# A decoder layer pair: top-k in two key halves on all partitions, late feature tiles in another bank, a double item moved, outputs copied ahead of scaling

## The chip, the cores and the metric

One core of a Trainium2 chip runs the whole kernel as one program. The metric is the device time of one execution in microseconds. The kernel before was run three times.

## What is computed

Two decoder layers over 256 prompt tokens and 8 samples of 8 new tokens, each sample with 1024 cached keys. In each layer one wide projection feeds three kinds of attention: A (six heads, three dilated windows), B (six heads; an indexer scores all keys and each query attends only to its best ones), C (four heads, the difference of two softmax maps). An output projection and a squared-ReLU MLP follow, each with a normalisation. The choice of keys in B is this part:

```python
score = einsum('bth,bths->bts', wi * H_IDX ** -0.5, relu(dots))
score = where(arange(L) <= q_pos, score, -inf)
_, sel = lax.top_k(score, topk)
```

For the samples `topk` is 256 of 1032 keys; for the prompt it is 64 of 256. As softmax does not depend on the order of the chosen keys, a mask that adds -1e30 to the others does the same.

## The kernel before

Five engines run five programs that are written out by hand and meet through semaphores. A layer has a projection stage (`PROJ`), an attention stage, the output projection, and the MLP. Weight tiles of 512 KB come through a ring of four buffers on SyncE's queue.

**Attention stage.** It has 16 units. Unit n is sample n % 8; units 0 to 7 hold the heads of A and the first half of C, units 8 to 15 those of B and the second half of C (`Unit`). Beside them run 16 items: prompt heads, with four maps in items 0, 1, 8 and 9 (C) and two in the others. `SLOTS` (L186) says which items a unit's step carries: one in units 0 to 12, two (13 and 14) in unit 13, one in unit 14.

**TensorE's order in a unit** (the loop over `UNIT[:-1]`): `turn` transposes the exponentials into banks 3 and 4; `logits` of the next unit go to banks 0 to 2; `item_turn` transposes the item before into bank 7; `item_logits` scores this one into banks 5 and 6; `values` multiplies by the cached values into bank 3; `item_outputs`; in units 0 to 6 half of a late feature tile (`MID`, eight matmuls of 320 columns into bank 5, L1362), `turn_out` of the unit's output, and the other half. These late tiles are eight feature tiles (`LATE`) that only the B units and later items need; the matmuls wait until VectorE has read the item's logits from bank 5 (`i_logit`), and ScalarE copies the result out (`feature`, L828).

**VectorE's order**: `read_logits` (L1723: add the bias, take the maximum over 1032 keys); `item_read` (the same for the item's maps, L1787); `read_outputs` (L1760 to L1764); `item_scale` (L1798 on: divide the item's exponentials by their sums, after ScalarE has made them); `place_outputs` (L1774) and `item_out` (L1816), which copy to `oT` and free banks 3 and 7; then rounds of the sample top-k. In units 8 on `turned_unit` and `turned_item` copy the transposes out of the banks, which ScalarE does in units 0 to 7 (there `turned_unit` at L923 also frees bank 4).

**Sample top-k.** 64 queries lie on 64 partitions with 1032 scores each (`work`). A round (`take8`) finds the eight largest (L1672) and overwrites them with -3e38 (L1674). 32 rounds take 256. Rounds start in the projection stage (18 in layer 0, 20 in layer 1, `early`); the rest is spread over units 0 to 6. After unit 6 the mask `sel` is made (L1877) and `sel_set` raised; TensorE waits for it at the head of the logits of unit 8, the first B unit, and adds the mask by matmuls with `selB` (L1253). The prompt's top-k (`prompt_take8`, L1711, L1714) takes one round in each of units 2 to 9, and its mask `psel` is wanted by item 10.

**SyncE's order.** Keys and values have two buffers each. In the step of unit n the queue waits for the logits of unit n+1 (`u_s`) and issues the keys of unit n+3; issues a late tile; waits for the outputs of unit n (`u_o`) and issues the values of unit n+2. For B units ScalarE issues the C keys and half of the C values, 8 and 4 DMAs, between its exponentials. At the end come the output projection's first four tiles (`MIXOUT`). In the last unit TensorE runs two of them over the finished heads (`mix_out`, L1355) before the last values.

A few lines that tell the order best:

```python
                    slots = SLOTS[u.n]
                    turn(u)
                    logits(UNIT[u.n + 1])
                    if slots[0]:
                        item_turn(slots[0] - 1)
                    item_logits(slots[0])
                    values(u)
                    if slots[0]:
                        item_outputs(slots[0] - 1)
```

## Time and profile before

| | us |
|---|---|
| median of three runs (lowest, highest) | 1401.47 (1400.32, 1403.46) |
| the profiled execution | 1395.17 |
| its span, first to last instruction | 1393.4 |
| TensorE busy, VectorE busy, ScalarE busy in the span | 1291.4, 549.8, 257.9 |

Times in the profile are microseconds from the span's start. A busy TensorE is not TensorE at its peak, as matmuls are pipelined; so each stage is read by which wait ends last in it. The attention stages lie at about 186 to 401 us (layer 0) and 859 to 1071 us (layer 1).

### The profile page before, as it was taken

What the parts mean: (1) busy time and instruction counts of PE and PEld (TensorE: products, weight loads), DVE (VectorE), ACT (ScalarE), POOL (GpSimd) and SP (SyncE); (2) the same over time, 40 slices, a digit from 0 to 9 for tenths busy, and PEclk for the clock granted to TensorE, in tenths of its full rate; (3) what the DMA queues carried; (4) which work ended last, traced back from release to release, by engine and by line L of the source; (5) the groups of instructions that cost most, each with busy time, mean ns of one, the idle gap of its engine ahead of it and who ended that gap; (6) DMA issues with size and microseconds to landing.
All of it is one profiled execution on the core that took longest, in us unless ns stands there. A gap on an engine that the chain in (4) does not pass through costs nothing.

```text
span 1393.4 us, 23104 instructions
## 1 busy us (share of the span) xinstructions
PE 1291.4 (93%) x8038; PEld 814.3 (58%) x8038; DVE 549.8 (39%) x1416; ACT 257.9 (19%) x647; POOL 60.2 (4%) x265
## 2 busy tenths in 40 slices
PE   5989898978899999999999999998889999999998
PEld 2534356645565666666666444665556667767775
DVE  1103688876554101011112079787756411100113
ACT  0111123322213111000003212433211311100001
POOL 1000000000001000000001000000000100000000
PEclk8999999999899999999999999999989999999999
DMA  9988879999943768887863686999994466675653
GB/s 357 227 278 261 287 261 375 345 293 346 308 151 113 273 241 289 302 298 255 331 219 137 211 303 218 326 371 331 347 351 170 143 240 213 217 285 211 211 211 136
DMA packets 189566, 363.80 MB, mean 261 GB/s; under 512 B 22912, under 2 KB 140360, under 8 KB 187786
## 3 DMA queue, kind: packets, MB, share of 16 engines
q1 hardware_dynamic: 155040, 345.62, 71.3%
q10 hardware_dynamic: 34410, 16.70, 5.0%
q8 instruction: 64, 1.05, 0.3%
q14 instruction: 52, 0.43, 0.1%
HBM read 354.17 MB, written 58.40 MB: 296 GB/s over the span
## 4 chain that ended last, share of the span: by engine, by line
PE 70%; DVE 8%; SPq 7%; DMA 5%; DVEq 4%; issue 3%; ACT 2%; ACTq 0%
PE psf L1055 22%; PE psf L1489 20%; SPq L519 6%; PE psf L1355 4%; PE psf L1401 3%; DMA ring<-in_tiles 3%; DVEq L1675 3%; PE psf L1072 3%; DVE m L1672 3%; PE psf L1472 3%; PE psf L1102 1%; PE psf L1290 1%; PE psf L1247 1%; PE psf L1362 1%; PE psf L1134 1%
## 5 line engine op out<-in xcount | busy, mean ns | idle before, releaser
L1055 PE MATMUL psf<-hT,ring 128*128 128x320 f32 x1184 | 328.0, 436 | 0.9 <-DMA ring<-in_tiles 0.6
L1055 PEld LDWEIGHTS psf<-hT,ring 128*128 128x128 f32 x1184 | 223.6, 191 | 109.1 <-issue 11.5
L1489 PE MATMUL psf<-big,ring 128*128 128x320 f32 x1024 | 278.9, 433 | 2.3 <-DVE big L1908 2.1
L1489 PEld LDWEIGHTS psf<-big,ring 128*128 128x128 f32 x1024 | 193.5, 190 | 88.6 <-issue 5.6
L1908 DVE TENSOR_TENSOR big<-sq 128x320 f32<-128x320 f32 x64 | 31.5, 492 | 246.4 <-ACT sq L1024 246.1
L1587 DVE TENSOR_SCALAR rstd<-psf,adaT 128x256 f32<-128x256 f32 x32 | 15.4, 482 | 247.9 <-PE psf L1489 233.1
L1362 PE MATMUL psf<-hT,ring 128*128 128x320 f32 x224 | 68.7, 450 | 12.5 <-DVE nmxi L1792 12.5
L1672 DVE MAX8 m<-workbuf 64x8 f32<-64x1032 f32 x64 | 78.5, 1227 | 3.6
L1247 PE MATMUL psf<-big,qs 128*32 128x512 f32 x512 | 71.2, 645 | 7.1 <-DVE sel L1877 7.1
L1674 DVE MATCH_REPLACE8 workbuf<-m,workbuf 64x1032 f32<-64x1032 f32 x64 | 77.4, 1209 | 0.0
L982 ACT ACTIVATE sq<-xT 128x320 f32<-128x320 f32 x32 | 15.0, 470 | 319.7 <-DVE xT L1591 319.7
L1355 PE MATMUL psf<-oT,ring 128*128 128x320 f32 x256 | 71.6, 435 | 2.2 <-DVE oT L1774 1.0
L1290 PE MATMUL psf<-big,ptbuf 128*32 128x128 f32 x2048 | 65.0, 281 | 7.9 <-DMA big<-in_pool_cv 7.9
L1024 ACT ACTIVATE sq<-psf 128x320 f32<-128x320 f32 x64 | 28.0, 437 | 236.9 <-PE psf L1055 224.1
L1290 PEld LDWEIGHTS psf<-big,ptbuf 128*32 128x32 f32 x2048 | 56.1, 112 | 14.4 <-issue 12.5
L1072 PE MATMUL psf<-ring,cz 128*32 128x512 f32 x336 | 50.6, 631 | 14.4 <-DVE cz L1523 8.7
L1355 PEld LDWEIGHTS psf<-oT,ring 128*128 128x128 f32 x256 | 47.8, 190 | 23.5 <-DVE xT L1591 1.8
L1401 PE MATMUL psf<-ring,hT 128*128 128x512 f32 x128 | 60.9, 620 | 0.0
L1534 DVE TENSOR_REDUCE adaT<-psf 128x36 f32<-128x144 f32 x24 | 7.3, 305 | 131.5 <-PE psf L1082 130.9
L1362 PEld LDWEIGHTS psf<-hT,ring 128*128 128x128 f32 x224 | 41.1, 194 | 29.5 <-DVE nmxi L1792 15.4
L828 ACT ACTIVATE zT<-psf,zscale 128x320 f32<-128x320 f32 x40 | 20.7, 528 | 159.1 <-PE psf L1055 67.8
L1723 DVE CUSTOM_DVE_ANT_0 S<-psf,sbias 128x1032 f32<-128x1032 f32 x32 | 39.4, 1231 | 25.7 <-PE psf L1253 18.3
(192 smaller groups left out, 1254.0 us busy)
## 6 DMA issues: line engine op xcount, KB each, us to landing
ring<-in_tiles SPq DMA_DIRECT2D x272, 512.0 KB, 4.6
big<-in_cache_a SPq DMA_DIRECT2D x64, 768.0 KB, 7.6
out_cache_a<-in_cache_a SPq DMA_DIRECT2D x64, 768.0 KB, 5.9
big<-in_pool_bk SPq DMA_DIRECT2D x128, 192.0 KB, 4.8
big<-in_pool_bv SPq DMA_DIRECT2D x128, 192.0 KB, 6.1
big<-in_pool_cv SPq DMA_DIRECT2D x192, 64.0 KB, 5.8
big<-in_pool_ck SPq DMA_DIRECT2D x128, 64.0 KB, 4.3
big<-in_pool_ck ACTq DMA_DIRECT2D x128, 64.0 KB, 5.2
```

Source lines behind the costliest of these rows:

```text
L519: sp.dma_start(dst[:, j, :], pool[ds(at[j] + l * N_PHYS, 1), :, w0:w0 + dst.shape[2]] .rearrange("o p w -> (o p) w")).then_inc(signal, 16)
L1055: ins = pe.matmul(ps[:, 0:T], ring[:, s, k, :], rhs[:, k, :], start=k == 0, stop=k == KD - 1)
L1072: ins = pe.matmul(bank[3][G * g:G * g + G, :], cz[:, c, :], wide(tile, kk), start=c < 4, stop=c >= 4)
L1247: ins = pe.matmul(psf[G * c:G * c + G, 512 * q:512 * q + w], qs[:, u.s, G * c:G * c + G], rhs, start=True, stop=not masked)
L1290: ins = pe.matmul(bank[3][G * c:G * c + G, 0:P], lhs, rhs, start=j == 0, stop=j == NPG)
L1355: ins = pe.matmul(wo_bank(m)[:, 0:T], ring[:, s, k, :], oT[:, AT_O[k], :], start=k == 0, stop=k == KD - 1)
L1362: ins = pe.matmul(ps[:, 0:T], ring[:, s, k, :], hT[:, k, :], start=k == 0, stop=k == KD - 1)
L1401: ins = pe.matmul(bank[v_bank(g, tt)], hT[:, 2 * s + kk, P * tt:P * tt + P], wide(ring[:, slot], kk), start=first, stop=last)
L1472: ins = pe.matmul(up_bank(m)[:, 0:T], spare[m][:, k, :], hT[:, k, :], start=k == 0, stop=k == KD - 1)
L1489: ins = pe.matmul(bank[6 + m % 2][:, 0:T], ring[:, s, k, :], uT[:, KD * q + k, :], start=q + k == 0, stop=q == 3 and k == KD - 1)
L1672: dve.max(m8[0:TS, 0, :], work)
L1674: dve.match_replace(work, m8[0:TS, 0, :], work, TAKEN)
```

## The change

`work` becomes 128 x 520: the low 64 partitions hold keys 0 to 511 of each query (and a pad of -3e38), the high 64 keys 512 to 1031. A copy of the scores is kept (`scores`). Each half takes its own 256 largest in 32 rounds, kept in order in `ranks`. `rank()` compares each half's list with the other's read backwards and finds for each half the least score that belongs to the common 256 (`bound`), and how many that equal it do. `select()` makes the mask from the scores with it, by a running sum for the ties. `selB` is loaded twice, and the mask's matmuls read the half that holds their keys.

In units 0 to 6 the late tile is eight matmuls in a row, into bank 4, behind the next unit's logits and ahead of the item and the values; it waits for ScalarE's copy of bank 4 (`u_tset`), and the next `turn` waits for the tile's copy. The item's logits follow the values. On VectorE each such unit scales the item of the unit before, right behind the read; outputs are read and placed, then the item is read. Sample rounds go up to five a unit (two ahead of the outputs, three behind the item), so that all are done in unit 2; `rank()` and `select()` stand in unit 3, the prompt's rounds in units 4 and 5 (five and three). From unit 7 on, `place_outputs` and `item_out` come ahead of `item_scale`. The double item (now 11 and 12) goes from unit 13 to unit 11.

```diff
+HALF = PAST // 2
+WIDTH = HALF + NT
...
-SLOTS = [*([n] for n in range(13)), [13, 14], [15], [ITEMS]]
+SLOTS = [*([n] for n in range(11)), [11, 12], [13], [14], [15], [ITEMS]]
...
-        workbuf = sb("workbuf", [P, L])
-        work = workbuf[0:TS, :]
+        workbuf = sb("workbuf", [P, 2 * WIDTH])
+        work, scores = workbuf[:, 0:WIDTH], workbuf[:, WIDTH:2 * WIDTH]
+        low, high = slice(0, TS), slice(TS, P)
...
-        sel = sb("sel", [P, L], BF16)
+        sel = sb("sel", [P, WIDTH], BF16)
+        ranks = sb("ranks", [P, TOPK_S])
+        bound = sb("bound", [P, 2])
...
         def late_bank(i):
-            return bank[5 if i else 3]
+            return bank[4 if i else 3]
...
                 at = None
                 for u in UNIT:
                     slots = SLOTS[u.n]
+                    late = u.n + 1 < len(LATE)
                     if not u.second:
                         turned_unit(u)
                         if slots[0]:
+                            exp_item(slots[0] - 1)
+                        if slots[0] and not late:
                             turned_item(slots[0] - 1)
                     if u.n + 1 < UNITS:
                         exp_unit(UNIT[u.n + 1])
-                    if slots[0] < ITEMS:
+                    if late:
+                        feature(LATE[u.n + 1], late_bank(u.n + 1))
+                        if slots[0]:
+                            turned_item(slots[0] - 1)
+                    elif slots[0] < ITEMS:
                         exp_item(slots[0])
                     was = at
                     if NB <= u.n + 3 < UNITS:
                         load_c_values(UNIT[u.n + 2], was)
                     for k in slots[1:]:
                         exp_item(k)
-                    if u.n + 1 < len(LATE):
-                        feature(LATE[u.n + 1], late_bank(u.n + 1))
                 root(0)
                 root(1)
...
                                 ins.then_inc(u_s.sem, 1)
                         if u.second:
                             for c in range(3):
-                                ins = pe.matmul(psf[G * c:G * c + G, 512 * q:512 * q + w], selB[:, u.b, :],
-                                                sel[:, 512 * q:512 * q + w], start=False, stop=True)
+                                half, at = (low, 0) if q == 0 else (high, HALF * (q - 1))
+                                ins = pe.matmul(psf[G * c:G * c + G, 512 * q:512 * q + w], selB[half, u.b, :],
+                                                sel[half, at:at + w], start=False, stop=True)
                                 if q == 2:
                                     ins.then_inc(u_s.sem, 1)
...
                     pe.wait_ge(u_exp.sem, u_exp.done(l, u.n))
                     pe.wait_ge(u_tset.sem, u_tset.free(l, u.n))
+                    if 0 < u.n < len(LATE):
+                        pe.wait_ge(z_set.sem, z_set.done(l, MADE_AT[LATE[u.n]]))
                     pe.sem_inc(passed, 1)
                     z0 = TS - NT - NT * u.b
                     for j in range(NPG // 2, NPG):
                     qt, g, w, maps = item(n)
                     pe.wait_ge(i_logit.sem, i_logit.free(l, n))
-                    if n < len(LATE):
-                        pe.wait_ge(z_set.sem, z_set.done(l, MADE_AT[LATE[n]]))
                     for m in range(maps):
                         if m == 2:
...
                     slots = SLOTS[u.n]
                     turn(u)
                     logits(UNIT[u.n + 1])
+                    if u.n + 1 < len(LATE):
+                        pe.wait_ge(u_tset.sem, u_tset.done(l, u.n))
+                        chunk(MID[l][u.n + 1], late_bank(u.n + 1), hT)
                     if slots[0]:
                         item_turn(slots[0] - 1)
-                    item_logits(slots[0])
+                    if u.n + 1 >= len(LATE):
+                        item_logits(slots[0])
                     values(u)
                     if slots[0]:
                         item_outputs(slots[0] - 1)
                     if u.n + 1 < len(LATE):
-                        pe.wait_ge(i_logit.sem, i_logit.done(l, slots[0]))
-                        late = MID[l][u.n + 1]
-                        part_of_chunk(late, late_bank(u.n + 1), range(KD // 2))
-                        turn_out(u)
-                        part_of_chunk(late, late_bank(u.n + 1), range(KD // 2, KD)).then_inc(tile_used, 1)
-                    else:
-                        turn_out(u)
+                        item_logits(slots[0])
+                    turn_out(u)
                     for k in slots[1:]:
                         item_turn(k - 1)
                         item_logits(k)
...
                 dve.drain()
                 scaled(5, 6, 7)
-            def take8():
-                dve.max(m8[0:TS, 0, :], work)
-                dve.drain()
-                dve.match_replace(work, m8[0:TS, 0, :], work, TAKEN)
-                dve.drain()
+            def take8(taken):
+                eight = ranks[:, 8 * taken:8 * taken + 8]
+                dve.max(eight, work)
+                dve.drain()
+                dve.match_replace(work, eight, work, TAKEN)
+                dve.drain()
+            def rank():
+                other, holds, n = work[:, 0:TOPK_S], work[:, TOPK_S:2 * TOPK_S], TOPK_S
+                for half, its in ((low, high), (high, low)):
+                    last = ranks[its, n - 1:n]
+                    dve.tensor_copy(other[half, :], bass.AP(last.tensor, last.offset, [list(last.ap[0]), [-1, n]]))
+                dve.drain()
+                dve.tensor_tensor(holds[low, :], ranks[low, :], other[low, :], ALU.is_ge)
+                dve.tensor_tensor(holds[high, :], ranks[high, :], other[high, :], ALU.is_gt)
+                dve.drain()
+                dve.tensor_scalar(other, holds, 0.5, -TAKEN, ALU.is_lt, ALU.mult)
+                dve.drain()
+                dve.tensor_tensor_reduce(out=other, in0=other, in1=ranks[:], scale=1.0, scalar=-TAKEN, op0=ALU.add,
+                                         op1=ALU.min, accum_out=bound[:, 0:1])
+                dve.drain()
+                dve.scalar_tensor_tensor(holds, ranks[:], bound[:, 0:1], holds, ALU.is_equal, ALU.mult)
+                dve.drain()
+                dve.tensor_reduce(bound[:, 1:2], holds, AX_X, ALU.add)
+            def select():
+                dve.tensor_scalar(sel[:], scores, bound[:, 0:1], None, ALU.is_equal)
+                dve.drain()
+                dve.tensor_tensor_scan(work, sel[:], sel[:], 0.0, ALU.add, ALU.max)
+                dve.drain()
+                dve.scalar_tensor_tensor(work, work, bound[:, 1:2], sel[:], ALU.is_le, ALU.mult)
+                dve.drain()
+                dve.scalar_tensor_tensor(work, scores, bound[:, 0:1], work, ALU.is_gt, ALU.add)
+                dve.drain()
+                dve.tensor_scalar(sel[:], work, 0.5, FAR, ALU.is_lt, ALU.mult).then_inc(sel_set.sem, 1)
             for l in range(DEPTH):
                     if made == START[l] + PAIRS:
                         dve.wait_ge(sc_sum.sem, sc_sum.done(l, 0))
-                        for q in range(2):
-                            dve.tensor_copy(work[:, 512 * q:512 * q + 512], bank[2][64 * q:64 * q + 64, :])
-                        dve.tensor_tensor(work[:, PAST:L], bank[7][0:TS, 256:256 + NT], smask[:], ALU.add
+                        dve.memset(work[low, HALF:WIDTH], TAKEN)
+                        dve.tensor_copy(work[:, 0:HALF], bank[2])
+                        dve.tensor_tensor(work[high, HALF:WIDTH], bank[7][0:TS, 256:256 + NT], smask[:], ALU.add
                                           ).then_inc(sc_copied.sem, 1)
                         dve.drain()
+                        dve.tensor_copy(scores, work)
                     for k in dots_behind(l, made):
                         weigh(k)
                     if turned is not None:
...
                     read_logits(UNIT[n + 1])
                     if u.second:
                         turned_item(slots[0] - 1)
+                    elif n:
+                        item_scale(n - 1)
+                    if n + 1 < len(LATE):
+                        upto = min(TOPK_S // 8, early + 5 * n + 2)
+                        while taken < upto:
+                            take8(taken)
+                            taken += 1
+                        if n == 3:
+                            rank()
+                        if n in (4, 5):
+                            prompt_take8()
+                            prompt_take8()
+                        read_outputs(u)
+                        if n:
+                            item_out(n - 1)
+                        place_outputs(u)
+                        item_read(n)
+                        upto = min(TOPK_S // 8, early + 5 * n + 5)
+                        while taken < upto:
+                            take8(taken)
+                            taken += 1
+                        if n == 3:
+                            select()
+                        if n == 4:
+                            prompt_take8()
+                            prompt_take8()
+                            prompt_take8()
+                        if n == 5:
+                            prompt_take8()
+                            dve.tensor_scalar(psel[:], psc[:], TAKEN / 2, FAR, ALU.is_gt, ALU.mult
+                                              ).then_inc(psel_set.sem, 1)
+                        continue
                     item_read(slots[0])
                     read_outputs(u)
+                    place_outputs(u)
+                    item_out(slots[0] - 1)
                     item_scale(slots[0])
-                    if n + 1 >= len(LATE):
-                        place_outputs(u)
-                    if slots[0]:
-                        item_out(slots[0] - 1)
-                    if n + 1 < len(LATE):
-                        place_outputs(u)
                     for k in slots[1:]:
                         turned_item(k - 1)
                         item_read(k)
                         item_scale(k)
                         item_out(k - 1)
-                    upto = min(TOPK_S // 8, early + (TOPK_S // 8 - early) * (n + 1) // (NB - 1))
-                    while taken < upto:
-                        take8()
-                        taken += 1
-                    if n == NB - 2:
-                        dve.tensor_scalar(sel[0:TS, :], work, TAKEN / 2, FAR, ALU.is_gt, ALU.mult
-                                          ).then_inc(sel_set.sem, 1)
-                    if 2 <= n < 2 + TOPK_P // 8:
-                        prompt_take8()
-                    if n == 1 + TOPK_P // 8:
-                        dve.tensor_scalar(psel[:], psc[:], TAKEN / 2, FAR, ALU.is_gt, ALU.mult).then_inc(psel_set.sem, 1)
                 turned_unit(UNIT[-1])
                 turned_item(ITEMS - 1)
                 dve.drain()
```

## Rows read from the trace of the kernel before

**Rows 1.** Windows: stretch, length, busy PE, PEld, DVE, ACT, POOL, clock, DMA share, GB/s.
```profile
186.00:291.00 105.00, 93.95 (x1025) 61.67 (x1023) 87.32 (x227) 38.88 (x111) 9.06 (x48) 0.98 0.96 329
291.00:379.50 88.50, 73.29 (x1020) 45.27 (x1021) 58.03 (x212) 24.10 (x78) 6.61 (x36) 0.90 1.04 334
379.50:401.00 21.50, 20.65 (x152) 14.43 (x151) 11.72 (x27) 1.05 (x2) 0.00 (x0) 1.00 0.28 99
```

**Rows 2.** Windows: first half of layer 0, from one unit's read to the next.
```profile
236.86:249.75 12.89, 11.17 (x140) 7.64 (x135) 11.02 (x31) 4.87 (x13) 1.14 (x6) 1.00 1.06 374
...
262.28:276.41 14.13, 12.61 (x131) 8.33 (x123) 11.02 (x30) 4.87 (x13) 1.14 (x6) 0.88 0.98 321
276.41:290.89 14.48, 10.20 (x108) 6.72 (x100) 11.22 (x31) 3.94 (x12) 0.09 (x1) 1.00 0.92 279
sum 92.58, PE 81.78 PEld 54.89 DVE 75.84 ACT 33.72 POOL 7.69; mean PE 11.68 PEld 7.84 DVE 10.83 ACT 4.82 POOL 1.10
```

**Rows 3.** Lines by form: TensorE, 186 to 300 us, layer 0's first half.
```profile
L1362 PE MATMUL psf<-hT,ring 128*128 128x320 f32 x112 | 35.1, 458 | 7.1 <-DVE nmxi L1792 7.1
L1247 PE MATMUL psf<-big,qs 128*32 128x512 f32 x144 | 17.7, 598 | 3.6 <-DVE sel L1877 3.6
```

**Rows 4.** Timeline: SyncE's queue around the halves' border and at the stages' ends.
```profile
279.55 3.99 SPq L519 DMA_DIRECT2D big<-in_pool_bv  x8
283.74 2.25 SPq L519 DMA_DIRECT2D big<-in_pool_cv  x4
290.85 4.51 SPq L519 DMA_DIRECT2D big<-in_pool_bk  x8
...
369.27 1.85 SPq L493 DMA_DIRECT2D ring<-in_tiles  x4
...
962.32 2.77 SPq L519 DMA_DIRECT2D big<-in_pool_bk  x5
...
1041.28 1.86 SPq L493 DMA_DIRECT2D ring<-in_tiles  x4
```

**Rows 5.** Timeline: TensorE in units 12 to 15, layer 0, then layer 1.
```profile
346.78 2.74 PE L1290 MATMUL psf<-big,ptbuf 128*32 128x128 f32 x64 [2.20 <-DMA big<-in_pool_cv]
...
363.09 0.43 PE L1297 MATMUL psf<-turnO,osb 128*128 128x64 f32 x2 [0.71 <-DVE osb L1764]
...
368.83 1.12 PE L1266 MATMUL psf<-ident,S 128*128 128x128 f32 x4
...
381.31 3.40 PE L1355 MATMUL psf<-oT,ring 128*128 128x320 f32 x12
...
1034.09 0.43 PE L1297 MATMUL psf<-turnO,osb 128*128 128x64 f32 x2 [0.71 <-DVE osb L1764]
...
1038.77 1.12 PE L1266 MATMUL psf<-ident,S 128*128 128x128 f32 x4
...
1050.84 3.40 PE L1355 MATMUL psf<-oT,ring 128*128 128x320 f32 x12
```

**Rows 6.** Lines by form: VectorE, 186 to 300 us, layer 0's first half.
```profile
L1672 DVE MAX8 m<-workbuf 64x8 f32<-64x1032 f32 x18 | 22.1, 1227 | 1.0
L1674 DVE MATCH_REPLACE8 workbuf<-m,workbuf 64x1032 f32<-64x1032 f32 x18 | 21.8, 1210 | 0.0
L1723 DVE CUSTOM_DVE_ANT_0 S<-psf,sbias 128x1032 f32<-128x1032 f32 x10 | 12.3, 1231 | 4.8 <-issue 1.8 <-PE psf L1253 1.6 <-PE psf L1247 1.5
...
L1711 DVE MAX8 m<-psc 128x8 f32<-128x256 f32 x6 | 2.4, 408 | 0.0
...
L1877 DVE TENSOR_SCALAR sel<-workbuf 64x1032 bf16<-64x1032 f32 x1 | 0.7, 691 | 0.1
```

**Rows 7.** Timeline: VectorE, a reciprocal behind the attention stage of layer 0.
```profile
396.78 2.15 DVE L1828 RECIPROCAL sq<-sq 128x320 f32<-128x320 f32 x1 [0.31 <-ACT sq L947]
```

**Rows 8.** DMA issues: around 369.3 us, then around 1041.3 us.
```profile
ring<-in_tiles SPq DMA_DIRECT2D x1, 512.0 KB, 6.8
...
ring<-in_tiles SPq DMA_DIRECT2D x1, 512.0 KB, 5.4
```

More of the change, by code:

```diff
@@ L414, in program @@
         consts = [(ident16[:], a["ident16"]), (onesd[:], a["onesd"]), (oneshd[:], a["oneshd"]),
-                  (rep[:], a["rep"]), (tmask[:], a["tmask"]), (selB[0:TS], a["selB"]),
+                  (rep[:], a["rep"]), (tmask[:], a["tmask"]), (selB[0:TS], a["selB"]), (selB[TS:P], a["selB"]),
                   (turnO[3 * G:, 6 * NT:], a["sumC"][0:G, 0:2 * NT]), (cmask[:], a["cmask"]), (smask[:], a["smask"])]
@@ L1355, in mix_out @@
                         ins = pe.matmul(wo_bank(m)[:, 0:T], ring[:, s, k, :], oT[:, AT_O[k], :], start=k == 0, stop=k == KD - 1)
-                    return ins
-                def part_of_chunk(t, ps, ks):
-                    s = slot_of(t)
-                    for k in ks:
-                        ins = pe.matmul(ps[:, 0:T], ring[:, s, k, :], hT[:, k, :], start=k == 0, stop=k == KD - 1)
                     return ins
@@ L1857, in _ @@
                         turned_item(slots[0] - 1)
+                    elif n:
[17 more added lines that the diff above has]
+                        while taken < upto:
+                            take8(taken)
+                            taken += 1
[10 more added lines that the diff above has]
+                        continue
                     item_read(slots[0])
                     read_outputs(u)
+                    place_outputs(u)
+                    item_out(slots[0] - 1)
                     item_scale(slots[0])
-                    if n + 1 >= len(LATE):
-                        place_outputs(u)
-                    if slots[0]:
-                        item_out(slots[0] - 1)
-                    if n + 1 < len(LATE):
-                        place_outputs(u)
                     for k in slots[1:]:
```

1 line of the change is left out of this document (removed).

## The prediction

> **What bounds the kernel now.** I read the stretches first [rows 1]. Each layer has an attention stage of about 190 us: eight units (one sample each) of heads A and C, then eight of heads B and C. In the first half VectorE is busy 87.3 of 105 us and the DMA engines' share is 0.96; in the second VectorE falls to 58.0 of 88.5 and the DMA share is 1.04. TensorE's 70 to 90% is spread over waits and is no bound of its own. So the halves have different limits: VectorE with the DMA engines close behind, then the DMA engines.
>
> Next the first half unit by unit [rows 2]. Seven units take 92.58 us, VectorE working 75.84 of them, the rest short waits inside its own order. The last two windows are the ones to look at: 14.1 and 14.5 us, DMA share 0.98 and 0.92, 321 and 279 GB/s. There something other than bytes ends the step. TensorE's groups name it [rows 3]: the first B logits (L1247) wait 3.6 us for the selection mask, and the late tile (L1362) waits 7.1 us in seven units for the item's maximum, because it goes into the bank that the item's logits have just left.
>
> Then SyncE's queue [rows 4]. Keys of unit n+3 are issued when the logits of unit n+1 are out, values of n+2 when the outputs of n are. Between 286.0 and 290.85 the queue stands idle; from 290.85 to 371.1 it issues almost without pause, and in layer 1 from 962.32 to 1043.1. Whatever moves 290.85 and 962.32 moves the second half; whatever makes TensorE faster inside that half is mostly hidden.
>
> Last the end of the stage [rows 5]. Values of unit 12 wait 2.2 us for their DMA in layer 0. After the outputs of unit 13 (363.52, 1034.52) the second item of the slot is turned and scored before unit 14 may be turned (368.83, 1038.77). Nothing of the DMA's is late there: a chain of TensorE, VectorE and ScalarE runs to the output projection at 381.31 and 1050.84.
>
> **The change, part by part.** *Top-k in halves.* Each round looks at 520 columns on 128 partitions instead of 1032 on 64. From the 256- and 1032-column searches [rows 6] a column costs (1227-408)/776 = 1.055 ns, so 520 columns cost 408+264*1.055 = 0.69 us; the replacing, 1210 ns for 1032 columns, comes to 0.68 alike. A round was 1.23+1.21 us and 0.22 of value load and gaps, 2.66; it becomes 1.6. There are 32 rounds a layer; 18 (layer 0) and 20 (layer 1) lie beside the projections, where TensorE waits for no round: worth nothing there. Of the 14 and 12 others the saving is 14.8 and 12.7 us of VectorE. Four rounds follow the first unit's read and now end before the second unit's logits do: that read starts about 0.5 us earlier.
>
> *What comes in.* rank() is nine instructions of 256 columns, at about 0.4 us each (a search of 256 takes 0.41), some 3.5 us. select() is five on 520 columns: two at 0.4, by the old mask's 0.69 for 1032, and two at 0.7; with gaps 2.5 us, and the scan. No row shows a scan. Below, it is a one-pass operation, 0.7 us; above, the slowest row per element, a reciprocal of 2.15 us for 320 columns [rows 7], would make it 3.5. I take 0.7, as a search is the nearest row. The Trainium skill (DVE: opcode table, instruction layouts, handler registers and perf-mode slots, section Datapath and trigger behaviour) says that the built-in scan runs at half throughput; no row here shows one, and by it the scan would be an estimated 1.3 us and the sum the same. It is the same because unit 4's late tile covers select(): VectorE has some 2.5 us to spare there; at 3.5 us it would cost about 1 us a layer. Prompt rounds, 1.4 to 1.5 us each by the same slope, go from one a unit in units 2 to 9 to five in unit 4 and three in unit 5; the second half loses them, where they were hidden.
>
> *Where the rounds stand.* VectorE runs in order. Units 0 and 1 of both layers, and unit 2 of layer 0, hold five, five and four rounds. After a unit's outputs are placed, TensorE needs 0.6 us to finish the turn and 2.2 for the next logits (L1247: 17.7 us in nine units, and the eight new keys) [rows 3], while VectorE reads the item (1 to 1.6 us) and does three rounds (4.8 us). The 1.2 us read (L1723) then starts 3 us or more late, the item's scaling behind it, and TensorE, done with the late tile (35.1/7 = 5 us), waits some 2 us in the item's turn with the values queued behind. Walked through like this, layer 0's units come to 14.9, 15.4, 12.8, 12.2, 13.4, 10.9 and 11.4 us: 91 instead of 92.6. Layer 1 gives 90 instead of 90.4.
>
> *Late tile.* It no longer waits for the item's maximum (7.1 us saved), nor do the second-half logits wait for the mask (3.6 us). But it now stands ahead of the values, so values' buffers come free 5 us later in each unit. SyncE feels that: V of unit 8 is issued when unit 6's outputs are out, about 283.7 instead of 279.55, and its 6.2 us of issues with the page numbers end near 290.4, just where keys of unit 10 were issued before (290.85). In layer 1 the same walk gives 963.2 for 962.32. So the mask's wait is gone, and the load that it held up is held by the queue ahead of it. **First half: -0.4 and +0.9 us.** Both ends: with VectorE's rounds hidden altogether it would be -5 a layer; if three units run slow (below), +8.
>
> *Double item to unit 11.* The piece from the outputs of unit 13 to the turn of unit 14 leaves the end: 368.83-363.52 = 5.3 us and 1038.77-1034.52 = 4.25 us. What is late next is the output projection's first tile. It is issued at 369.27 and 1041.28 behind the last values on SyncE's queue and lands 6.8 and 5.4 us later [rows 4, 8]: 376.1 and 1046.7. The chain would be there at 376.0 and 1046.6. So **-5.2 and -4.1 us**, nothing more unless the queue moves too. In unit 11 the piece must hide before the wait for unit 12's values. It costs more there, because ScalarE issues twelve DMAs (6 us at the 0.5 that SyncE's take) ahead of the second exponential. Unit 12's values then start some 2 us after 346.78, and unit 13's have their own later DMA to wait for.
>
> *Outputs ahead of scaling* frees the unit's bank 1 to 2 us sooner in units 7 to 14, under the DMA bound: 0. The pad's memset, copies and the second mask row group lie beside the projections: 0.
>
> **Sum**: -0.4+0.9-5.2-4.1 = -8.8 us. The profiled execution took 1395.17 us (span 1393.4), so 1386.4; it lies 6.3 us under the median of the runs, 1401.47, and the same difference there gives **1392.7 us**. About 0.2% (2.8 us) is what a measurement of this kernel can tell from no change.
>
> **Rivals.** *The first half gains as well.* For it: two idle stretches go, and the walk has only three crowded units; if TensorE's and VectorE's waits overlap better than I have them, keys of unit 10 go out 4 to 5 us earlier in each layer and the tile at the end with them. 1401.47-8.8-9 = 1384. Chance 0.22.
>
> *The bytes decide.* For it: shares of 1.04 and more. Then the tail's gain is given back, as the loads end no earlier and unit 11's detour costs the queue 3 us a layer: about 1400. Against it: after 379.5 the DMA engines' share falls to 0.28 while the chain still runs. A page's rule points this way: the Trainium skill (DMA: Bandwidth & Descriptors, Specifications) puts the HBM limit per core at about 358 GB/s. The trace does not agree as a ceiling: 321 GB/s stands in a unit window and SyncE's idle time beside it. Chance 0.15.
>
> *Slower.* One mechanism: TensorE's waits in the crowded units bring its granted clock down. Before, one such unit (262.28 to 276.41) shows a granted 0.88, a mix of the 2.4 and 1.2 GHz levels, after a wait ahead of its late tile, and takes 1.4 us more than the mean. Now tile and values both follow such a wait: I price 2.8 us a unit, three units a layer, 16.8 us: 1392.7+16.8 = 1409.5. It decides once keys of unit 10 are issued over 5 us later than now. Against it: the other six of the seven windows, of which one stands there, show a granted 1.00 [rows 2]. Chance 0.13.
>
> That the change does not do what it says is excluded by the code: the rounds do shrink.
>
> **How the numbers follow.** Forecast 0.50, the others 0.22, 0.15 and 0.13. Faster by over 0.2% is the forecast and the first rival, 0.72, plus 0.02 of the byte case: 0.74. Within: the rest of the byte case, 0.13. Slower: 0.13. The range takes in the first rival (1384) and the byte case (1400 and a run's spread): 1384 to 1402, leaving out the slower case and a little below.
>
> **What would show it.** MAX8 rows of 0.69 us and 32 rounds a layer; no wait of L1247 for the mask; no late tile waiting for the item's maximum; a scan of 0.7 to 1.3 us with nobody waiting for it; units 0 and 1 longer than before, units 5 and 6 shorter; keys of unit 10 within 1 us of 290.85 and 962.32; the projection's first matmul waiting for its tile near 376 and 1047. I am wrong if those keys move by over 2 us, or if unit 12's values start over 4 us late.

## The result, and the profile after

The changed kernel took 1398.99 us (median of 20 runs, 1393.4 to 1408.59) against 1403.23 of the kernel before in the same rounds: ratio 0.9968, 95% interval 0.9954 to 0.9982. A second timing of it gave 1.0004 (0.9986 to 1.0022). So the gain is 4.2 us in the first timing, half of the forecast 8.8, and none that can be told from zero in the second. Its profiled execution took 1398.59 us (span 1396.8). That of the kernel before, 1395.17, lies under all 20 timed runs of that kernel, so the two traces tell where time moved; how much it is, the ratios tell.

Windows over the first half, the second half and the end of layer 0's stage, columns as in [rows 1]:

```profile
186.64:292.21 105.57, 99.49 (x1025) 61.57 (x1021) 77.20 (x256) 36.91 (x106) 10.29 (x49) 0.95 0.94 317
292.21:380.00 87.79, 77.51 (x1027) 45.50 (x1028) 55.53 (x197) 25.30 (x83) 6.68 (x36) 0.90 1.08 343
```

VectorE (third pair) gave up 10 us of the first half, 77.20 for 87.32, and the half is no shorter. Unit by unit, to be held against [rows 2]:

```profile
198.86:213.33 14.47, 14.27 (x144) 9.46 (x143) 10.74 (x33) 4.82 (x16) 2.17 (x12) 1.00 0.91 310
213.33:231.13 17.80, 15.75 (x134) 9.13 (x133) 13.08 (x41) 5.51 (x17) 1.13 (x6) 0.71 0.92 296
231.13:243.50 12.37, 10.91 (x137) 7.03 (x136) 11.05 (x33) 4.54 (x13) 0.76 (x4) 1.00 0.90 305
243.50:255.84 12.34, 12.23 (x137) 7.93 (x136) 11.03 (x32) 4.54 (x13) 2.03 (x5) 1.00 1.02 359
255.84:268.73 12.89, 12.45 (x143) 8.14 (x142) 11.00 (x49) 4.42 (x13) 1.81 (x10) 1.00 1.04 360
268.73:278.60 9.87, 9.24 (x125) 5.58 (x124) 8.77 (x38) 3.78 (x11) 0.09 (x1) 1.00 1.06 364
278.60:292.21 13.61, 12.59 (x148) 7.62 (x147) 4.36 (x19) 4.17 (x13) 1.13 (x7) 1.00 1.09 353
sum 93.35, PE 87.44 PEld 54.90 DVE 70.04 ACT 31.79 POOL 9.12; mean PE 12.49 PEld 7.84 DVE 10.01 ACT 4.54 POOL 1.30
```

The sum is 93.35, before 92.58. Unit 1 stands out by length and by its granted clock of 0.71, unit 6 (the last row) by 13.6 us in which VectorE works 4.4 and TensorE 12.6. The lines of TensorE by form (186 to 300 us) answer to [rows 3]:

```profile
L1066 PE MATMUL psf<-hT,ring 128*128 128x320 f32 x128 | 36.5, 438 | 0.1
L1258 PE MATMUL psf<-big,qs 128*32 128x512 f32 x132 | 17.4, 638 | 0.0
L1347 PE MATMUL psf<-ident,S 128*128 128x128 f32 x20 | 3.9, 301 | 6.1 <-DVE S L1846 3.3 <-DVE S L1841 2.8
```

The late tile and the mask are waited for no longer (0.1 and 0.0, before 7.1 and 3.6). In their place the item's turn waits 6.1 us for VectorE's scaling. TensorE's timeline shows where, in unit 1 and at unit 7:

```profile
209.80 4.58 PE L1066 MATMUL psf<-hT,ring 128*128 128x320 f32 x16
216.34 0.44 PE L1347 MATMUL psf<-ident,S 128*128 128x128 f32 x2 [1.96 <-DVE S L1846]
216.71 2.67 PE L1305 MATMUL psf<-big,ptbuf 128*32 128x128 f32 x64
...
225.52 3.14 PE L1258 MATMUL psf<-big,qs 128*32 128x512 f32 x16
...
294.37 0.69 PE L1347 MATMUL psf<-ident,S 128*128 128x128 f32 x2 [2.44 <-DVE S L1841]
294.98 1.23 PE L1332 MATMUL psf<-zT 64*128 64x256 f32 x4
296.14 3.64 PE L1305 MATMUL psf<-big,ptbuf 128*32 128x128 f32 x64
```

Behind the wait of 1.96 us the values take 2.67 us and the next logits 3.14; behind the wait of 2.44 the values take 3.64. Where the granted clock is 1.00 they take 1.95 and 1.92; from 294.98 to 300.13 it is 0.54. So the unit behind the seven, unit 7, takes 13.85 us, where the kernel before took 8.85 (its row second):

```profile
292.21:306.06 13.85, 10.96 (x129) 6.35 (x130) 6.83 (x24) 3.92 (x14) 1.12 (x7) 0.75 1.03 324
```

```profile
290.89:299.74 8.85, 7.77 (x131) 4.86 (x130) 7.49 (x27) 2.89 (x9) 1.25 (x7) 1.00 0.78 233
```

SyncE's queue, against [rows 4]:

```profile
285.70 4.38 SPq L525 DMA_DIRECT2D big<-in_pool_bv  x8
...
293.38 4.85 SPq L525 DMA_DIRECT2D big<-in_pool_bk  x8
300.27 0.81 SPq L525 DMA_DIRECT2D big<-in_pool_bv  x2
...
374.15 1.85 SPq L499 DMA_DIRECT2D ring<-in_tiles  x4
...
1047.32 1.85 SPq L499 DMA_DIRECT2D ring<-in_tiles  x4
```

Keys of unit 10 go out at 293.38 (before 290.85), values of unit 9 at 300.27 (before 295.46, the row behind those shown), the last tiles 4.9 and 6.0 us later than before. At the end of the stage:

```profile
337.34 3.55 PE L1305 MATMUL psf<-big,ptbuf 128*32 128x128 f32 x64 [0.72 <-DMA big<-in_pool_cv]
...
344.75 1.12 PE L1347 MATMUL psf<-ident,S 128*128 128x128 f32 x4 [1.99 <-DVE S L1841]
...
348.74 1.12 PE L1281 MATMUL psf<-ident,S 128*128 128x128 f32 x4
...
355.83 0.43 PE L1305 MATMUL psf<-big,ptbuf 128*32 128x128 f32 x8
...
381.71 3.40 PE L1367 MATMUL psf<-oT,ring 128*128 128x320 f32 x12
...
1054.20 3.40 PE L1367 MATMUL psf<-oT,ring 128*128 128x320 f32 x12
```

The double item stands open in unit 11, 342.75 to 348.74, and is gone from the end; the projection starts at 381.71, as before (381.31 in [rows 5]), and at 1054.20 (1050.84).

### The profile page after: what moved, and what is told of

It reads as the page before. It is cut to its first block, busy times and chain, and to the rows that moved or that the text cites. A ratio compares the mean times of both kernels' runs of the same rounds, so it can differ in the third digit from the quotient of the medians.

```text
span 1396.8 us, 23149 instructions
## 1 busy us (share of the span) xinstructions
PE 1305.9 (93%) x8038; PEld 811.5 (58%) x8038; DVE 494.5 (35%) x1444; ACT 256.3 (18%) x647; POOL 62.0 (4%) x265
## 4 chain that ended last, share of the span: by engine, by line
PE 75%; SPq 7%; DVE 5%; DMA 5%; issue 3%; DVEq 2%; ACTq 1%; ACT 1%
PE psf L1066 25%; PE psf L1493 19%; SPq L525 5%; PE psf L1305 5%; PE psf L1367 4%; DMA ring<-in_tiles 4%; PE psf L1406 4%; PE psf L1476 3%; PE psf L1083 2%; PE psf L1258 2%; PE psf L1145 1%; PE psf L1332 1%; PE psf L1401 1%; DMA big<-in_pool_cv 1%; PE psf L1171 1%
## 5 line engine op out<-in xcount | busy, mean ns | idle before, releaser
L1066 PE MATMUL psf<-hT,ring 128*128 128x320 f32 x1408 | 392.0, 436 | 2.0 <-DMA ring<-in_tiles 1.5
L1591 DVE TENSOR_SCALAR rstd<-psf,adaT 128x256 f32<-128x256 f32 x32 | 15.4, 482 | 247.8 <-PE psf L1493 232.6
L1305 PE MATMUL psf<-big,ptbuf 128*32 128x128 f32 x2048 | 72.4, 301 | 2.0 <-DMA big<-in_pool_cv 2.0
L1305 PEld LDWEIGHTS psf<-big,ptbuf 128*32 128x32 f32 x2048 | 62.4, 121 | 9.2 <-issue 7.8
L1258 PE MATMUL psf<-big,qs 128*32 128x512 f32 x512 | 66.1, 612 | 0.0
L1677 DVE MAX8 ranks<-workbuf 128x8 f32<-128x520 f32 x64 | 44.8, 700 | 3.7 <-issue 0.4
L1679 DVE MATCH_REPLACE8 workbuf<-ranks,workbuf 128x520 f32<-128x520 f32 x64 | 43.8, 684 | 0.3 <-issue 0.3
L1406 PEld LDWEIGHTS psf<-ring,hT 128*128 128x128 f32 x128 | 23.6, 194 | 30.2 <-issue 30.2
L880 ACT ACTIVATE znew<-S,nmx 128x8 f32<-128x8 f32 x32 | 9.6, 300 | 164.3 <-DVE nmx L1764 164.3
```

What stands on the lines that cost most here:

```text
L1066: ins = pe.matmul(ps[:, 0:T], ring[:, s, k, :], rhs[:, k, :], start=k == 0, stop=k == KD - 1)
L1258: ins = pe.matmul(psf[G * c:G * c + G, 512 * q:512 * q + w], qs[:, u.s, G * c:G * c + G], rhs, start=True, stop=not masked)
L1305: ins = pe.matmul(bank[3][G * c:G * c + G, 0:P], lhs, rhs, start=j == 0, stop=j == NPG)
L1406: ins = pe.matmul(bank[v_bank(g, tt)], hT[:, 2 * s + kk, P * tt:P * tt + P], wide(ring[:, slot], kk), start=first, stop=last)
L1677: dve.max(eight, work)
L1679: dve.match_replace(work, eight, work, TAKEN)
```

## The experiments

Each kernel was timed beside the kernel before. "Stage" is, in its one profiled execution, from the first unit's read to the first matmul of the output projection, layer 0 and layer 1; what lies outside these stages varied by up to 11.5 us between traces, 9 of them between two of one kernel (b_newslots and b_slots_again), and is left out by it.

| run | median us | ratio (95%) | stage, us |
|---|---|---|---|
| before | 1403.23 | | 195.2, 191.5 |
| b_again (one run) | 1397.55 | | 196.3, 190.3 |
| changed | 1398.99 | 0.9968 (0.9954 to 0.9982) | 195.1, 194.4 |
| a_again | 1402.15 | 1.0004 (0.9986 to 1.0022) | 197.6, 192.9 |
| a_oldslots | 1406.89 | 1.0032 (1.0015 to 1.0049) | 196.9, 198.8 |
| b_newslots | 1391.53 | 0.9915 (0.9894 to 0.9936) | 191.3, 189.4 |
| b_slots_again | 1387.92 | 0.9893 (0.9869 to 0.9917) | 193.3, 190.9 |
| unit7 | 1400.03 | 0.9975 (0.9953 to 0.9997) | 193.1, 195.7 |
| prompt_spread | 1405.14 | 1.001 (0.999 to 1.0031) | 200.5, 197.6 |
| four | 1396.75 | 0.9968 (0.9948 to 0.9988) | 196.2, 185.8 |
| spread | 1389.67 | 0.9912 (0.9883 to 0.994) | 191.2, 190.7 |
| s_again | 1391.77 | 0.9922 (0.9893 to 0.9951) | 190.3, 187.6 |
| spread_unit7 | 1390.15 | 0.9913 (0.9893 to 0.9934) | 189.1, 191.6 |
| s_oldout | 1396.51 | 0.9966 (0.9947 to 0.9984) | 192.1, 191.9 |
| values_first | 1389.65 | 0.9895 (0.9866 to 0.9925) | 185.6, 189.0 |
| halves_only | 1385.28 | 0.9872 (0.9838 to 0.9906) | 186.5, 185.1 |
| h_again | 1380.07 | 0.9847 (0.982 to 0.9873) | 183.5, 184.7 |
| h_outputs | 1388.94 | 0.9907 (0.9884 to 0.9931) | 184.5, 185.6 |
| h_outputs2 | 1384.32 | 0.9887 (0.9865 to 0.9909) | 186.1, 185.1 |
| h_crowded | 1408.43 | 1.0023 (1.0001 to 1.0045) | 196.7, 196.8 |

**Both kernels again, and the double item by itself.**

> The kernel before once more, for its profile alone. If its first profile was typical, keys of unit 10 go out at 290 to 291.5 us and 962 to 963.5 us after the span's start and the projection's tiles at 369 to 370 and 1041 to 1042; if that profile was merely a lucky one (its 1395.2 us lie under all of the 20 timed runs of it), these come 2 to 5 us later.

> The changed kernel once more: its ratio to the kernel before, 0.997 so far, and a second profile. Theory (first half given back): the 2.4 us wait in unit 7's item turn ahead of its values, the slow values behind it, and unit 1 of about 17.8 us all come again, and values of unit 9 go out near 300 us. Rival (one unlucky execution): units 1 and 7 within 1.5 us of their neighbours, values of unit 9 near 296, span about 5 us shorter.

In b_again keys of unit 10 go out at 292.15 and 964.33, 1.3 and 2.0 us later than in the first trace, the last tiles at 371.12 and 1043.61: the first trace was a little early. Part of this is the start of the stage itself. Counted from the stage's first read, the two traces of the kernel before have these keys at 104.8 and 105.3 us (layer 1: 103.0 and 103.1), those of the changed kernel at 106.7 and 106.1 (106.5 and 104.9).

In a_again the keys are at 289.89 and 967.21, the tiles at 374.02 and 1049.23. Values of unit 9 (297.47) only look early in layer 0: the stage began 2.8 us earlier, and they stand 113.65 us behind its first read, 113.63 in the first trace. The theory's wait in unit 7 came again, its 17.8 us in unit 1 did not; that unit took 15.29 us with this row:

```profile
210.51:225.80 15.29, 13.21 (x141) 8.00 (x139) 13.09 (x40) 5.52 (x17) 1.13 (x6) 1.00 1.02 351
225.80:239.49 13.69, 10.34 (x130) 6.92 (x130) 11.07 (x33) 4.53 (x13) 0.76 (x4) 0.88 0.83 284
```

That is the crowded unit at a granted 1.00: the lower clock was worth 17.80-15.29 = 2.5 us in the first trace. Here it fell one unit later (0.88), where 13.69 stand for 12.37.

```diff
-SLOTS = [*([n] for n in range(11)), [11, 12], [13], [14], [15], [ITEMS]]
+SLOTS = [*([n] for n in range(13)), [13, 14], [15], [ITEMS]]
```

> The changed kernel with the double item back in unit 13, all else as changed. Theory (the tail's chain set the end, and the move was worth about 9 us): 6 to 9 us slower than the changed kernel, so 1403 to 1408 us, ratio to before 1.000 to 1.004. Rival (bytes decide the end, the double item was hidden or its detour in unit 11 costs as much): within 2 us of the changed kernel.

> The kernel before with the double item moved to unit 11 and nothing else. Theory: the tail's chain gains 5.2 and 4.1 us, up to the landing of the last tiles, so 1394 to 1397 us, ratio 0.9935 to 0.996, faster than the whole change. Rival (bytes decide): 1401 to 1404, ratio 0.999 to 1.001.

> The kernel before with the double item moved to unit 11 once more, for a closer interval: 1390 to 1395 us; the prediction's own step (9.3 us) says 1394.

(The diff is that of a_oldslots; the other two are its reverse on the kernel before.) The double item is worth 4.7 us in the changed kernel (1406.89-1402.15, same chip; 6 to 9 were expected) and 11.6 and 15.9 in the kernel before (against 1403.17 and 1403.77 beside it). The one-part kernel beats the whole change, by 10.6 us on one chip (1402.15-1391.53): so much the other parts cost together. The rival of the bytes falls: nothing of the loads was touched. The stages of its two traces are only 2 to 5 us shorter in layer 0 and 2 at most in layer 1. But these two executions lie 6.4 and 4.3 us over their medians (1397.91 and 1392.25), and the two of the kernel before 8 and 5.6 under theirs; so these traces cannot show where the 12 to 16 us come from, and it stays open.

**The rounds' number in a unit.**

```diff
-                        upto = min(TOPK_S // 8, early + 5 * n + 2)
+                        upto = min(TOPK_S // 8, early + 3 * n + 1)
...
-                        upto = min(TOPK_S // 8, early + 5 * n + 5)
+                        upto = min(TOPK_S // 8, early + 3 * n + 3)
...
-                        if n == 3:
-                            rank()
+                        if n == 5:
+                            rank()
```

(spread; `select()` goes to unit 5 too, the prompt's rounds to units 2 to 8. In four, 4 stands for 5 and nothing else changes; in prompt_spread only the prompt's rounds move, to units 4 to 9.)

> The changed kernel with three rounds a unit in units 0 to 4 in place of five, the ranking and selection in unit 5, the prompt's rounds spread over units 2 to 8. Theory B (the crowding makes units 0 to 2 longer and lowers the granted clock there): units 0 and 1 of 14.5 and 15 to 18 us come to 12.5 to 13.5, the last unit's first-half read 3 to 5 us earlier in each layer, ratio 0.991 to 0.995. Rivals A and C: the time moves by under 2 us.

> The changed kernel with four rounds a unit in place of five, ranking and selection left in unit 3. Theory B (five rounds a unit are more than units 0 and 1 cover, and the granted clock falls behind the wait): about half to all of what spreading to three gained, unit 0 about 13.4 and unit 1 about 14 us at a granted 1.00, 1391 to 1397 us, ratio 0.992 to 0.996. Rival (what the spreading gained came from the prompt's rounds or the later ranking): units 0 and 1 shorter, but the time within 2 us of the changed kernel, 0.998 to 1.000.

> The changed kernel with the prompt's eight rounds spread over units 4 to 9 and the top-k rounds left at five a unit. Theory B: units 0 and 1 as they were, the time within 2 us of the changed kernel, ratio 0.997 to 1.001. Rival (the five and three prompt rounds of units 4 and 5 are what costs): 4 us or more faster, under 0.995.

Spread, layer 0's units 0 and 1, held against the rows of 14.47 and 17.80:

```profile
195.42:208.27 12.85, 12.66 (x138) 8.32 (x137) 7.81 (x26) 4.82 (x16) 2.00 (x11) 1.00 0.93 324
208.27:221.60 13.33, 12.86 (x140) 8.00 (x139) 10.16 (x35) 5.52 (x17) 1.33 (x7) 1.00 1.03 361
```

Five, four and three rounds a unit give 0.997 to 1.000, 0.997 and 0.992: from five to three it is 0.0046 to 0.0092, 6 to 13 us. Four against five is not clear of the noise, and less than the 0.992 to 0.996 expected. Its trace shows a reason: in layer 0 the last two rounds fall into unit 3, beside ranking and selection, and TensorE waits 3.04 us there for VectorE's outputs (`osb`):

```profile
236.20:252.29 16.09, 13.05 (x131) 7.92 (x130) 13.87 (x38) 4.54 (x13) 0.46 (x3) 0.79 1.02 352
```

In layer 1, where the rounds end in unit 2, unit 3 takes 12.34 us, and the seven units 86.7, against 93.1 and 92.0 in the two traces of the changed kernel. In layer 0 they take 93.0, against 93.4 and 93.3. So ranking and selection count as the rounds do; spread moved them with the rounds, and no run moved them alone.

The prompt's rounds are not it: spread out, they leave the time where it was or a little longer (1.001). Put into the second half they lengthen units there: the reads of units 9 to 12 come 11 to 12 us apart where 9.5 to 9.8 stood (layer 0).

**Unit 7, and the values ahead.**

```diff
+                    if u.n == NB - 1:
+                        values(u)
                     if slots[0]:
                         item_turn(slots[0] - 1)
...
-                    values(u)
+                    if u.n != NB - 1:
+                        values(u)
```

(unit7, without ScalarE's part; spread_unit7 has the same on spread. In values_first, VectorE's scaling of the item also goes behind its read of the outputs.)

> The changed kernel with unit 7's values issued on TensorE ahead of item 6's turn, and ScalarE's exponential of unit 8 ahead of its copy of item 6. Theory A (values of unit 7 behind VectorE's scaling of item 6 hold up values of unit 9 on SyncE's queue, the step my walk left out): no 2.4 us wait ahead of values(7), values of unit 9 about 4 us earlier (296 instead of 300), the last tiles with them, 3 to 8 us faster than the changed kernel, ratio 0.993 to 0.997. Rival B (crowded units 0 and 1): within 2 us of the changed kernel. Rival C (late tile ahead of the values): the same as B.

> The changed kernel with the rounds spread to three a unit and unit 7's values ahead of item 6's turn. Theory A on top of B (the wait in unit 7 costs the queue 3 us or so in each layer): 2 to 6 us under the kernel with the rounds spread alone, ratio 0.986 to 0.990. Rival (the second half takes up what unit 7 gives): within 2 us of it, 0.990 to 0.992.

> The changed kernel with the values right behind the logits in units 0 to 7, the late tile, the unit's output turn and the item behind them, and the rounds spread as in the run before. Theory C (the late tile ahead of the values keeps their buffers 5 us longer, and so V(8), K(10) and the rest of the queue): V of unit 8 goes out 3 us or more earlier than in the run with the rounds spread, K(10) near 287 to 289, ratio 0.985 to 0.990. Rival (a unit's length is set by VectorE and its round trips, wherever the values stand): as the run with the rounds spread, within 2 us.

unit7's ratio, 0.9975, lies between the two of the changed kernel, as the rivals have it, and on top of spread it is worth nothing (0.9913 for 0.9912 and 0.9922). The wait in unit 7 went and values of unit 9 went out at 297.16, but the end did not move. values_first puts V of unit 8 88.6 us behind the stage's first read (spread: 95.0), as its theory has it, and the median stays (1389.65 for 1389.67), as the rival has it. Its ratio, 0.9895, lies in the theory's range too, and its interval overlaps that of spread; so a few us stay open.

**The old order of the first half.** halves_only has the smaller rounds, `rank()` (unit 5), `select()` (unit 6) and the double item in unit 11; late tile, item and outputs stand as in the kernel before.

```diff
-                    upto = min(TOPK_S // 8, early + (TOPK_S // 8 - early) * (n + 1) // (NB - 1))
+                    upto = min(TOPK_S // 8, early + (TOPK_S // 8 - early) * (n + 1) // (NB - 3))
...
+                    if n == NB - 3:
+                        rank()
                     if n == NB - 2:
-                        dve.tensor_scalar(sel[0:TS, :], work, TAKEN / 2, FAR, ALU.is_gt, ALU.mult
-                                          ).then_inc(sel_set.sem, 1)
+                        select()
```

(In h_crowded the first of these lines has `early + 5 * n + 5`, and `rank()` and `select()` stand in unit 3.)

> The kernel before with the top-k in halves and the double item in unit 11, but the old order of late tile, item and outputs; four to three rounds a unit up to unit 4, ranking in unit 5, selection in unit 6. Theory (the new order of the first half is what gave the gain back, the smaller rounds are worth something): at or under the kernel before with the double item moved (1391.5 us), ratio 0.986 to 0.991. Rival (the smaller rounds bring nothing, other waits set the units' length): 0.991 to 0.993, as that kernel.

> The uncrowded kernel of the old order once more, for a closer interval: 1383 to 1389 us. If the smaller rounds are worth something by themselves, it lies 3 us or more under the kernel before with the double item moved; if not, within 2 us of it.

> The changed kernel with three rounds a unit once more, for a closer interval. If the late tile ahead of the values costs anything by itself, it lies 3 us or more above the uncrowded kernel of the old order; if not, within 2 us of it.

> The kernel with the top-k in halves, the double item in unit 11 and the old order of the first half, but with five rounds in units 0 and 1 and the ranking and selection in unit 3, as the change has them. Theory B (the number of rounds in a unit is what costs): units 0 and 1 two to three us longer than in the uncrowded kernel, 4 to 10 us slower than it in all, ratio 0.991 to 0.998. Rival D (crowding costs only where late tile, item and values stand in the new order): within 2 us of the uncrowded kernel, 0.985 to 0.990.

h_again is the fastest kernel of all and beats b_newslots and spread, 7.9 us under b_slots_again on one chip (0.0043 in the ratios of their first runs): that is what the smaller rounds are worth, done two units earlier. s_again lies 11.7 us above it (4.4 in the first runs): that is what the new order of the first half and of the outputs costs, with rounds placed a little differently. h_crowded lies 28 us above it, with the same work, where 4 to 10 were expected: units 0 to 2 are 8.6 and 6.2 us longer in its trace (layers 0 and 1), unit 3, with ranking and selection, 2.5 and 4.4, and the granted clock is 0.90 in unit 1. The late tile's row in TensorE's lines by form, first in h_again, then in h_crowded (186 to 300 us):

```profile
L1369 PE MATMUL psf<-hT,ring 128*128 128x320 f32 x112 | 33.5, 442 | 3.1 <-DVE nmxi L1834 3.1
```

```profile
L1369 PE MATMUL psf<-hT,ring 128*128 128x320 f32 x112 | 36.9, 478 | 11.6 <-DVE nmxi L1834 11.6
```

The wait for the item's maximum, 7.1 us in [rows 3], is itself made by VectorE's work ahead of it: small rounds, spread, leave 3.1 of it, crowded ones with ranking and selection make 11.6. Three of h_again's units:

```profile
199.29:210.13 10.84, 10.75 (x133) 7.30 (x131) 7.86 (x30) 4.83 (x16) 1.13 (x7) 1.00 0.94 319
210.13:223.61 13.48, 13.39 (x176) 9.11 (x179) 10.83 (x35) 6.35 (x18) 1.99 (x11) 1.00 1.06 384
223.61:235.65 12.04, 11.70 (x153) 7.87 (x149) 9.98 (x33) 4.44 (x13) 1.31 (x7) 1.00 1.07 377
```

TensorE works nearly through, the granted clock stays at 1.00, and the DMA engines move up to 384 GB/s.

**Outputs ahead of scaling**, added to the old order and taken from the new one (here the latter):

```diff
                     read_outputs(u)
+                    item_scale(slots[0])
                     place_outputs(u)
                     item_out(slots[0] - 1)
-                    item_scale(slots[0])
```

> The kernel of the last expectation but one of the second group (top-k in halves, double item in unit 11, old order of the first half), with the outputs put away ahead of the item's scaling from unit 7 on, as the change has it. Prediction's step (outputs ahead of scaling are worth nothing, the DMA bounds the second half): within 2 us of that kernel, ratio 0.985 to 0.990. Rival (the bank freed earlier lets the next unit turn earlier): 3 us or more faster, 0.982 to 0.985. Other rival (the item's probabilities come later, and values behind the item's turn with them): 3 us or more slower, 0.990 and up.

> The kernel of the old order with top-k in halves, double item in unit 11 and outputs put away ahead of scaling, once more. If this order costs something by itself, ratio 0.989 to 0.992 as in its first run, against 0.987 and 0.985 without it; if that was chance, 0.983 to 0.988.

> The changed kernel with three rounds a unit and the item's scaling ahead of the outputs again from unit 7 on, as before. If outputs ahead of scaling cost something, 4 to 8 us under the kernel with three rounds a unit: ratio 0.984 to 0.989. If they are worth nothing, as the prediction has it, 0.991 to 0.993. If they gain, above 0.994.

In the new order it gains 0.0044 to 0.0054, 6 to 8 us. TensorE's turn in unit 10 shows it, in s_oldout:

```profile
321.85 0.63 PE L1290 MATMUL psf<-ident,S 128*128 128x128 f32 x4 [2.21 <-DVE oT L1813]
322.41 1.57 PE L1258 MATMUL psf<-big,qs 128*32 128x512 f32 x8
```

Without that wait (s_again) the reads of units 10 and 11 lie 9.3 us apart, with it 13.4. In the old order the two runs stand 0.0015 to 0.006 above the two without it, and of the four pairs of intervals three overlap: a loss of 2 to 8 us by the ratios, or none. That is not settled, but there is no gain.

## Why the prediction was wrong

**Right.** The rounds: MAX8 0.70 us, replacing 0.68, a round 1.6 (200.25 to 201.85). `rank()` took 3.5 us, `select()` nobody waited for, though its scan is dearer than my 0.7:

```profile
252.51 1.24 DVE L1707 TENSOR_TENSOR_SCAN workbuf<-sel 128x520 f32<-128x520 bf16 x1
```

The Trainium skill (DVE: opcode table, instruction layouts, handler registers and perf-mode slots, section Datapath and trigger behaviour) has the scan at half throughput; the trace comes near it, 1.24 us beside the 0.70 of a search of the same 520 columns. The mask's wait went. Units 0 and 1 were put at 14.9 and 15.4 us, with a wait of about 2 us in the item's turn: measured 14.47, 15.29 at a granted 1.00, and 1.96.

**The step that failed** is "First half: -0.4 and +0.9 us". Keys of unit 10 moved by 2.5 and 4.0 us against the first trace of before, past the 2 us I had set as the limit, values of unit 9 by 4.8 and 5.5, and the last tiles by 4.9 and 6.0. Counted from the stage's first read, over both traces of each kernel, it is still 1.4 and 2.6 us for the keys, and 5.1 and 5.0 for the tiles: the half lost 1 to 3 us a layer, and the queue lost more behind it. Beside b_newslots my sum has +0.5 us for all but the double item; it was 10.6.

Two terms were missing from the walk. First, the granted clock: I kept it for a rival, three units a layer at 2.8 us. In the two traces of the changed kernel it fell in unit 1 or 2 of all four layers, by 1.3 to 2.5 us where a like row at 1.00 can be set beside it (the two units above, and 16.87 us at 0.90 for 15.27 at 1.00 in layer 1; for unit 2 of layer 1, 12.87 and 12.88 us at 0.87, there is none); too little for that rival, too much for 0. Second, unit 7. It has no late tile between the next logits and the item's turn, so its values stand open behind the scaling of item 6 (2.44 us, then values at 3.64), and the unit takes 13.85 us for 8.85. That the wait is there is shown; that it sets the end is not, as unit7 gained nothing sure by removing it. The row ahead of that wait, unit 6, also took 13.61 us where I had 11.4: TensorE is busy for 12.59 of them, so there the walk was short of TensorE's own work.

What is shown to set the time is how much of VectorE's work stands in one unit, rounds with ranking and selection: three rounds a unit gave 6 to 13 us in the new order, five cost 28 in the old one.

I had priced the crowded units 0 and 1 rightly but for the clock and still called the half even, because I held its 91 us against a half of 92.6. The useful comparison was the same work spread: 89.2 in spread (195.42 to 284.66), 86.0 in h_again (199.29 to 285.25).

**The double item.** I said -9.3 us. Alone it gave 11.6 and 15.9, in the changed kernel 4.7: right in sign, and in the changed kernel halved. With the item moved alone the tile's landing bounds the end, as I had it, in one layer of each trace (the projection waits 0.36 us for it in layer 0 of b_newslots, 0.34 in layer 1 of b_slots_again). In the changed kernel the tiles are issued 4.9 and 6.0 us later, and still the projection waits for none (rows at 381.71 and 1054.20). I also said that it must hide in unit 11 with values of unit 12 about 2 us later; it stands open there for 6 us and those values start at 355.83, 9 us later, which I had named as a sign of error. From unit 11's values on (337.34, a wait of 0.72 us for their data) TensorE waits for no DMA up to the projection, and the chain that ended last runs through the double item: its 6 us are not hidden. What they replace are waits for data: units 12 to 14 then run at 9.6 to 9.9 us with their data there, while a_oldslots waits 2.91 and 0.82 us for the values of units 12 and 13 (layer 0).

**Outputs ahead of scaling: 0** was wrong in the changed kernel, 6 to 8 us. I took the second half to be under the DMA bound throughout; in the new order a unit such as unit 10 is set by TensorE's and VectorE's round trips.

**The rivals.** The bytes do not decide at 1400: the same bytes end in 1380, and that the changed kernel lies near 1400 is no sign of them. The Trainium skill (DMA: Bandwidth & Descriptors, Specifications) gives about 358 GB/s of HBM per core; h_again moves 384 in a unit, so for this kernel on one core it is no ceiling; the measurement decides. The 321 GB/s that I held against it lie below it and show nothing; the 374 in [rows 2] do. The first half gaining too (1384) is what halves_only does (1385.28), in the old order and without the crowding.

## What to carry to other kernels

Making work smaller earned next to nothing here, where it was then packed tighter: on an engine that runs in order, how much stands between two hand-overs of one unit counts, not the sum. A wait that names a small producer (here the item's maximum) should be followed one step further back, to what that engine was doing before; thinning that out took away more than half of the wait with no new order. And where a change has several parts, the part with the plain price (here one line) is worth timing alone.

## What the runs showed of the hardware that was not expected

Behind a wait of TensorE of 2 us the granted clock of a unit fell to a mix of 2.4 and 1.2 GHz in one execution (0.71, with 1.96 us of wait), and stayed at 1.00 in another (with 1.97 us of wait, the unit of 15.29 us). One kernel's executions lie up to 15 us apart (1393.4 to 1408.59), and a trace is one of them: both traces of the kernel before lie under its median, by 8 us (1403.23-1395.17) and 5.6 (1403.17-1397.55).
